# A hybrid attention and state-space layer on eight cores: x's decay product read from PSUM, CB moved ahead in the scan, and a round's six conv chunks in even parts behind attention's units

## The edit

In the scan the decay product reads the transposed x straight from bank 3, ScalarE copies x ahead of the exponential, CB of all four blocks goes into banks 4 to 7 at the start, and B's transposes go through banks 3 and 2 in two lots; both masks and copies have four buffers. In attention a unit of a full tile is followed by three matmuls of x, so that a round's six chunks are spread evenly over its 16 units, and z takes banks 6, 4, 5, 7. The dt projection comes ahead of q and k, and what follows from dt moves from attention into q and k. The out projection waits for m by chunk; the first two FFN groups start on the first half of the columns; the last part of the down projection goes block by block for both halves; PLE's second product comes after its gate.

```diff
-V0, QK0, DT0, XZ0, G0, PA0, PB0, OUT0, UP0, DN0, PG0, PLE0, PG1 = 0, 2, 6, 7, 19, 23, 25, 29, 31, 43, 49, 50, 51
+V0, DT0, QK0, XZ0, G0, PA0, PB0, OUT0, UP0, DN0, PG0, PLE0, PG1 = 0, 2, 3, 7, 19, 23, 25, 29, 31, 43, 49, 50, 51
...
+def _dn_blk(half, kg):
+    return DN0 + (2 * half + kg if kg < 2 else 4 + half)
...
-            self.xat = {8: (1, 4, 7), 4: (0, 2, 3), 5: (0, 2, 4)}[self.nu]
+            nu = self.nu
+            self.xto = [24 * (k + 1) // nu for k in range(2 * nu)]
+            self.xid = {}
+            for c in range(5):
+                self.xid[1 + min(k for k in range(2 * nu) if self.xto[k] >= 8 * (c + 1))] = c
...
-        bm_tm = [scr_b(4096 + i * 1024, 512) for i in range(2)]
-        cbm = [scr_b(6144 + i * 1024, 512) for i in range(2)]
-        xtm = [scr_b(8192 + i * 1024, 512) for i in range(2)]
-        xwb = [scr_b(10240 + i * 1024, 512) for i in range(2)]
+        bm_all = scr_b(4096, 2048)
+        bm_tm = [bm_all[:, i * 512:(i + 1) * 512] for i in range(4)]
+        cbm = [scr_b(8192 + i * 1024, 512) for i in range(4)]
+        xtm = [xtw[3][:, i * 256:(i + 1) * 256].bitcast(BF16) for i in range(2)]
+        xwb = [xtw[3][:, 512 + i * 256:768 + i * 256].bitcast(BF16) for i in range(2)]
...
+        ZBANK = (6, 4, 5, 7)
...
+            def x_mm(T, r, i0, i1):
+                for i in range(i0, i1):
+                    cc, kc = 6 * r + i // 8, i % 8
+                    ps = bank(6 + cc % 2)[:, 0:T.ncol]
+                    if kc == 0:
+                        w.wait_ge(*C.at('w_in', T.w0 + _x_blk(cc // 3)))
+                        w.wait_ge(*C.room('ps%d' % (6 + cc % 2), 'x_mm', T.n, cc))
+                    ins = e.matmul(ps, lhsT=wblk(T, _x_blk(cc // 3))[:, kc, cc % 3 * 128:cc % 3 * 128 + 128], rhs=hT[:, kc, 0:T.ncol],
+                                   start=(kc == 0), stop=(kc == 7))
+                    if kc == 7:
+                        ins.then_inc(*C.inc('x_mm', T.n, cc))
+                        C.also('w_used', T.w0 + _x_blk(cc // 3), of=('x_mm', T.n, cc))
...
-                        if k % T.nu in T.xat:
-                            x_mm(T, 3 * (2 * r + k // T.nu) + T.xat.index(k % T.nu))
-                        if r == 0 and k == 2:
-                            decays(T)
-                        if r == 0 and k == 5:
-                            dt_turned(T)
+                        x_mm(T, r, T.xto[k - 1] if k else 0, T.xto[k])
...
 # scan, TensorE
+                def trb(j):
+                    w.wait_ge(*C.room('ps%d' % (3 - j), 's_trb', T.n, j))
+                    ins = None
+                    for b in range(2 * j, min(2 * j + 2, T.nb)):
+                        for g in range(4):
+                            ins = e.transpose(out=bankb(3 - j)[0:nt, (b % 2) * 512 + g * 128:(b % 2) * 512 + (g + 1) * 128],
+                                              in_=R1[:, 16 + g, cols(T, b)], identity=identb)
+                    ins.then_inc(*C.inc('s_trb', T.n, j))
...
                 cb(0)
+                if T.nb > 1:
+                    cb(1)
                 stage1(0)
+                for b in range(2, T.nb):
+                    cb(b)
+                for j in range((T.nb + 1) // 2):
+                    trb(j)
                 for p in range(np_):
                     if p + 1 < np_:
                         stage1(p + 1)
                     for cc in range(16 // np_ * p, 16 // np_ * (p + 1)):
                         gate(cc)
                     stage2(p)
-                    if p % 4 == 1 and p // 4 + 1 < T.nb:
-                        cb(p // 4 + 1)
...
 # out projection, FFN and down, TensorE
-                w.wait_ge(*C.at('m_add', T.n, 7))
...
+                        for kc in range(8):
+                            w.wait_ge(*C.at('m_add', T.n, kc))
+                            ins = e.matmul(bank(bk_)[0:T.bs, :], lhsT=mT[:, kc, b * 128: b * 128 + T.bs], rhs=wv[:, kc, 0:512],
+                                           start=(kc == 0), stop=(kc == 7))
...
+                    w.wait_ge(*C.at('norm_h', T.n, 'ffn', 1))
+                    for cg in range(2):
+                        up(T, cg, 0, 256)
+                        norm_tr(T, 'ffn', 2 + cg)
+                    w.wait_ge(*C.at('norm_h', T.n, 'ffn', 3))
+                    for cg in range(2):
+                        up(T, cg, 256, 512, False)
...
+                for b in range(T.nb):
+                    part(0, 2, b)
+                    if b >= 2:
+                        norm_tr(T, 'ple', b - 2)
+                    part(1, 2, b)
...
 # attention and scan, ScalarE
+                        if k in T.xid:
+                            x_id(T, 6 * r + T.xid[k])
...
+                    x_id(T, 6 * r + 5)
+                    x_silu(T, 6 * r)
+                    x_silu(T, 6 * r + 1)
+                    z_silu(T, 4 * r)
+                    x_silu(T, 6 * r + 2)
+                    x_silu(T, 6 * r + 3)
+                    z_silu(T, 4 * r + 1)
+                    x_silu(T, 6 * r + 4)
+                    z_silu(T, 4 * r + 2)
+                    x_silu(T, 6 * r + 5)
+                    z_silu(T, 4 * r + 3)
...
+                    w.wait_ge(*C.at('s_trx', T.n, p))
+                    w.wait_ge(*C.room('xtm%d' % i, 's_xtm', T.n, p))
+                    e.activation(out=xtm[i][0:nt, :], in_=bankb(3)[0:nt, 0:512], func=AF.Copy).then_inc(*C.inc('s_xtm', T.n, p))
...
 # scan, VectorE
-                    e.tensor_tensor(out=xwb[i][0:nt, :].rearrange("p (h d) -> p h d", h=8), in0=xtm[i][0:nt, :].rearrange("p (h d) -> p h d", h=8),
+                    e.tensor_tensor(out=xwb[i][0:nt, :].rearrange("p (h d) -> p h d", h=8),
+                                    in0=bankb(3)[0:nt, 0:512].rearrange("p (h d) -> p h d", h=8),
                                     in1=exo[0:nt, b, 32 + 8 * g:40 + 8 * g].unsqueeze(2).to_broadcast([nt, 8, 64]), op=ALU.mult).then_inc(
-                                        *C.inc('s_xw', T.n, p))
+                                        *C.inc('s_xw', T.n, p, frees=('s_trx', T.n, p)))
```

More of the change, by code:

```diff
@@ L385, in values, with dt_proj @@
                     C.also('w_used', T.w0 + V0 + half, of=('v_mm', T.n, i))
+            def dt_proj(T):
+                wv = weights(T, DT0)
+                w.wait_ge(*C.room('ps7', 'p_pre', 'dt_mm', T.n))
+                for b in range(T.nb):
+                    ins = mm_tm(e, bank(7)[0:T.bs, b * 32:(b + 1) * 32], wv, hT, b, T.bs, 8, 32)
+                ins.then_inc(*C.inc('p_pre', 'dt_mm', T.n))
+                C.also('w_used', T.w0 + DT0, of=('p_pre', 'dt_mm', T.n))
             def qk_ss(T, c):
@@ L409, in qk @@
                         qk_ss(T, c - 1)
+                    if c == 7:
+                        decays(T)
+                    if c == 9:
+                        dt_turned(T)
                     if c >= 10 and T.kv_out:
@@ L412, in qk @@
                 qk_ss(T, 15)
[L413 to L418, removed]
                 if T.kv_out:
@@ L560, in stage1 @@
                     ins.then_inc(*C.inc('s_ex', T.n, p, frees=('s_rhs', T.n, p)))
[L561 to L564, removed]
                 def stage2(p):
@@ L659, in out_proj, with up @@
                     scan_state(T)
-                for b in range(max(0, T.nb - 2), T.nb):
-                    norm_tr(T, 'ffn', b)
-            def ffn(T):
[L664 to L671, removed]
+            def up(T, cg, c0, c1, start=True):
+                for v in range(2):
+                    wv = weights(T, UP0 + cg // 2)
+                    bk_ = 2 * (cg % 3) + v
+                    if start:
+                        w.wait_ge(*C.room('ps%d' % bk_, 'u_mm', T.n, cg, v))
+                    for kc in range(8):
+                        ins = e.matmul(bank(bk_)[:, c0:c1], lhsT=wv[:, kc, v * 256 + cg % 2 * 128:v * 256 + cg % 2 * 128 + 128],
+                                       rhs=hT[:, kc, c0:c1], start=(start and kc == 0), stop=(kc == 7), skip_group_check=True)
+                    if c1 == T.ncol:
+                        ins.then_inc(*C.inc('u_mm', T.n, cg, v))
+                        C.also('w_used', T.w0 + UP0 + cg // 2, of=('u_mm', T.n, cg, v))
@@ new lines, in ffn @@
+            def ffn(T):
+                if T.nb == 1:
+                    norm_tr(T, 'ffn', 0)
+                    w.wait_ge(*C.at('norm_h', T.n, 'ffn', 0))
+                else:
+                    w.wait_ge(*C.at('norm_h', T.n, 'ffn', 1))
[5 more added lines that the diff above has]
+                        up(T, cg, 256, 512, False)
+                for cg in range(0 if T.nb == 1 else 2, 24):
+                    up(T, cg, 0, T.ncol)
@@ new lines, in down, with part @@
+            def down(T):
+                def part(half, kg, b):
+                    bk_ = DBANK(half, b)
+                    wv = weights(T, _dn_blk(half, kg))
+                    w.wait_ge(*C.at('gu', T.n, 8 * kg + 7))
+                    if kg == 0:
+                        w.wait_ge(*C.room('ps%d' % bk_, 'down_mm', T.n, half, 2, b))
```

(116 more changed lines are left out.)

123 lines of the change are left out of this document (59 added, 64 removed).

## What the kernel has to compute

```python
h = rmsnorm(x); q, k, v, z, xbc, dt_raw, gates = split(h @ w_in)
ya = band_attention(rmsnorm(q), rmsnorm(k), v, rel_bias)      # own chunk of 64 and 8 before it
xs, bm, cm = split(silu(causal_conv4(xbc))); dt = softplus(dt_raw + dt_bias)
# scan over chunks, per group g and head r; acs = cumsum(dt * a)
cb = einsum('bign,bjgn->bijg', cc, bc)
y  = einsum('bijg,bijgr,bjgrp->bigrp', cb, decay, dt * xs) + (cc . h) * exp(acs)
wj = exp(last - acs) * dt * xs
h  = h * exp(last) + einsum('bjgn,bjgrp->bgrpn', bc, wj)
yb = rmsnorm((y + d_skip * xs) * silu(z))
x += (gate_a * (ya @ w_proj_a) + gate_b * (yb @ w_proj_b)) @ w_out
x += (gelu(conv3(u_g)) * conv3(u_v)) @ w_down                  # u = rmsnorm(x) @ w_up
x += sigmoid(rmsnorm(x) @ w_ple_gate) * (pe @ w_ple)
```

## The kernel as it stood

| | before |
|---|---|
| median of 3 runs (lowest to highest) | 4915.1 us (4891.15 to 5034.45) |
| profiled execution, its time; span | 4882.13 us; 4880.6 us |
| busy: PE, DVE, ACT, POOL | 79%, 55%, 47%, 17% |
| mean granted TensorE clock, core 3 | 0.910 |
| chain that ended last | PE 60%, DVE 13%, issue 10%, ACT 10%, DMA 7% |

### One profiled run, no edit

One profiled execution on the slowest core, in us unless ns is written; L12 is line 12 of the kernel. 1 busy time (PEld: TensorE's weight loads), 2 busy tenths in 40 slices (PEclk: granted clock), 3 DMA queues, 4 the chain that ended last, 5 costly groups with the idle time before them and its releaser, 6 DMA issues.

```text
span 4880.6 us, 72051 instructions; the slowest of 8 cores (4860.3 to 4880.6 us)
## 1 busy us (share of the span) xinstructions
PE 3876.0 (79%) x22191; PEld 1732.4 (35%) x22191; DVE 2669.7 (55%) x5210; ACT 2315.3 (47%) x3858; POOL 829.1 (17%) x887
## 2 busy tenths in 40 slices
PE   4777777789877997789977998789977897779944
PEld 2233332334323443234423443234423343234432
DVE  2575434566546654467456654467345665476533
ACT  3543345534565335544455345644455345654342
POOL 1041200312003110122103110122003121041111
PEclk9989988899998998999988999989999998989956
DMA  7747971134311452123421343123411344123457
GB/s 159 164 95 185 212 192 50 59 104 161 113 63 55 145 170 95 63 78 139 161 79 47 137 147 103 70 78 134 156 65 57 106 155 148 59 70 134 142 193 249
DMA packets 97665, 584.57 MB, mean 120 GB/s; under 512 B 11844, under 2 KB 15888, under 8 KB 43152
## 3 DMA queue, kind: packets, MB, share of 16 engines
q1 hardware_dynamic: 72912, 478.79, 28.5%
q0 software_dynamic: 24384, 101.18, 10.2%
HBM read 555.33 MB, written 79.88 MB: 130 GB/s over the span
## 4 chain that ended last, share of the span: by engine, by line
PE 60%; DVE 13%; issue 10%; ACT 10%; DMA 7%; DVEq 0%; ACTq 0%; POOL 0%; SPq 0%; POOLq 0%
PE PS L345 37%; PE PS L352 12%; DVE SCR L1175 4%; DMA wsl<-wall 3%; ACT R L837 2%; ACT SCR L857 2%; PE PS L454 1%; DVE R L1154 1%; DMA wsl<-wscr 1%; PE PS L435 1%; ACT SCR L916 1%; PE PS L550 1%; PE PS L553 1%; DVE SCR L1238 1%; ACT SCR L756 1%
## 5 line engine op out<-in xcount | busy, mean ns | idle before, releaser
L345 PE MATMUL PS<-hT,wsl 128*128 128x512 bf16 (+1 forms) x8640 | 1897.1, 373 | 193.6 <-DVE xhalo L1183 87.0
L345 PEld LDWEIGHTS PS<-hT,wsl 128*128 128x128 bf16 x8640 | 783.8, 102 | 1150.4 <-issue 393.5
L1327 DVE SCALAR_TENSOR_TENSOR SCR<-PS,cst_sb,SCR 128x511 f32<-128x511 f32 (+3 forms) x864 | 557.8, 689 | 170.0 <-ACT SCR L969 167.4
L1175 DVE SCALAR_TENSOR_TENSOR SCR<-PS,cst_sb,SCR 128x511 f32<-128x511 f32 (+5 forms) x648 | 444.6, 687 | 264.3 <-ACT SCR L857 234.0
L969 ACT ACTIVATE SCR<-PS,cst_sb 128x512 f32<-128x512 f32 (+1 forms) x432 | 314.4, 733 | 351.7 <-PE PS L345 348.1
L1543 POOL TENSOR_TENSOR R<-SCR 128x512 bf16<-128x512 f32 (+1 forms) x216 | 250.4, 1159 | 1032.0 <-ACT SCR L975 1028.6
L756 ACT ACTIVATE SCR<-xt 128x1024 bf16<-128x1024 f32 (+1 forms) x66 | 69.7, 1057 | 701.2 <-DVE xt L1306 360.3
L837 ACT ACTIVATE R<-PS 128x1024 bf16<-128x1024 f32 (+2 forms) x488 | 310.8, 660 | 167.3 <-PE PS L435 161.2
L454 PE MATMUL PS<-R,vb 128*64 128x512 bf16 (+2 forms) x976 | 167.9, 332 | 259.3 <-DVE R L1154 232.7
L352 PE MATMUL PS<-wsl,R 128*128 128x512 bf16 (+1 forms) x1584 | 353.7, 385 | 17.9 <-DMA wsl<-wall 12.1
L1154 DVE TENSOR_TENSOR R<-R,Et 128x512 bf16<-128x512 bf16 (+2 forms) x320 | 125.7, 396 | 380.0 <-ACT R L837 377.5
(11 more groups left out here) (192 smaller groups left out, 5267.8 us busy)
## 6 DMA issues: line engine op xcount, KB each, us to landing
wsl<-wscr SPq DMA_DIRECT2D x336, 1024.0 KB, 5.0
wsl<-wscr SPq DMA_DIRECT2D x64, 768.0 KB, 4.2
wsl<-wall POOLq DMA_DIRECT2D x42, 1024.0 KB, 13.5
wscr<-wsl SPq DMA_DIRECT2D x42, 1024.0 KB, 11.0
R<-xp SPq DMA_DIRECT2D x32, 512.0 KB, 8.0
xt<-xp POOLq DMA_DIRECT2D x32, 512.0 KB, 6.5
yp<-xt POOLq DMA_DIRECT2D x32, 512.0 KB, 8.6
wsl<-wall POOLq DMA_DIRECT2D x8, 768.0 KB, 10.0
```

The lines of the kernel that those rows point to most:

```text
L345: ins = e.matmul(out, lhsT=wv[:, kc, c:c + 128], rhs=srcT[:, kc, c0:c0 + ncol], start=(kc == 0), stop=(kc == nk - 1))
L1175: e.scalar_tensor_tensor(out=acc[:, s:N], in0=ps[:, 0:N - s], scalar=K('cw', cc * 4 + tap), in1=acc[:, s:N], op0=ALU.mult, op1=ALU.add).th ...
L1327: e.scalar_tensor_tensor(out=acc[:, s:N], in0=ps[:, 0:N - s], scalar=K('fw', chn * 3 + tap), in1=acc[:, s:N], op0=ALU.mult, op1=ALU.add).t ...
```

## Expected

TensorE was taken to bound most stretches, elsewhere waiting on VectorE or ScalarE chains; about 52 us a tile over eight tiles, the first with less, a quarter taken off, is 310 us: 4915 less 310 gives 4605 us, range 4470 to 4760.

## On the chip

The edit saved 5.2% of the run time.

The changed kernel takes 0.9476 of the time of the kernel before, 95% interval 0.9419 to 0.9533. The median of its four runs is 4701.1 us (4642.6 to 4860.9), against 4974.8 us (4891.2 to 5045.6) for the kernel before over four runs.

The account below looks back on a forecast made before the run.

Parts of the forecast that it names:

- For the scan: Scan: reading PSUM for the decay product and CB ahead together save 30 us a tile.
- attention's new order: Attention: even parts of x shorten the bias product's wait, separate z banks most of the last tap's; 15 us a tile.
- all the rest: Dt's chain, by-chunk wait, split first groups, down's block order: some 10 us a tile, less 3 for new weight stalls.
- The quarter: Whole sum over eight tiles: a quarter taken off the gain for waits that move elsewhere.
- 18.1 us a tile of waits on the mask: Scan: CB ahead takes away four waits, 18.1 us in sum, part of that VectorE's same lag.
- The step that failed first: Scan's decay product: reading PSUM saves 0.8 to 1.7 us in each of 16 steps, 14 to 28 us a tile.
- the step of 4.36 us: Scan: steps in which TensorE is not held are 4.36 us apart, against 6.50 with a slow decay product.
- The other side that the prediction feared: Scan and attention: VectorE's six operations stay the scan's limit, only CB waits less half won; 4840 us, within 2%: 0.08.

## Afterwards

### Why the prediction's time held though two of its steps did not

The prediction said 4605 us, 4470 to 4760, from 52 us a tile with a quarter taken off for waits that move elsewhere, 39 us in each of eight tiles. The changed kernel took 4643 to 4649 us in the two runs compared, and the gain was 246 us by the spans, 31 a tile. The time was held; its terms were not. For the scan it had 30 us a tile and 19 came, for attention's new order 15 and about 2 were lost, for all the rest 7 and 13 came. The quarter, which no row gave, covers the difference, and part of the closeness is luck of the base: the sum started from 4915 us, and from the 4882 us of the profiled execution the same gain leads to 4572.

The main cause is CB ahead in the scan: the product of C and B of all four blocks is made at the start, so that its mask no longer stands in VectorE's queue behind a step while TensorE waits for it. With CB, its mask and B's transposes alone put back, the kernel took 4772 to 4791 us, and its scan 884 us instead of 744, where the kernel before had 895. The prediction counted 18.1 us a tile of waits on the mask and held part of them for VectorE's lag, to be won by the other edit. They were worth 17.5 us a tile by themselves (140 over eight tiles, of the 246): 16 us of waits, and a slower TensorE behind each. The profile shows the granted clock of the scan at 0.87 with them and 1.00 without, and a pair of matmuls at 1.06 us behind a wait of 5.45 us against 0.60 later; these are the two levels of the clock, 1.2 and 2.4 GHz. By the Trainium skill's page "TensorE: Matmul & The Clock Gate", section "What's actually happening", the low clock is the default state and activity releases it; the trace agrees, with the slow pair behind the stop and the fast one further on.

The step that failed first: "reading PSUM should save 0.8 to 1.7 us in each of 16 steps", 14 to 28 us a tile, leaving the scan "just above TensorE's own pace". The product itself did fall from 1.53 to 0.69 us. But it had been slow only because it ran beside GpSimd's right-hand side, and once it got out of the way the next VectorE operation with two SBUF inputs, the multiplication of the decays by CB, started with the right-hand side: 0.71 us became 1.75. The two together rose from 2.24 to 2.44 us a step. With the product alone moved back to SBUF the scan took 792 us, so the source is worth 6 us a tile with CB ahead. Without CB ahead it and the earlier copy of x are worth 1.3 together (895 against 884 us in all). The scan stopped at 5.89 us a step, not near 4.36; it comes to 4.37 when GpSimd's right-hand sides of three blocks in four are left out, and the kernel then takes 4521 to 4532 us. By the Trainium skill's page "SBUF — State Buffer", section "SBUF: two separate sides", VectorE and GpSimd share a pair of ports that one instruction holds whole, and on VectorE's side operations with two SBUF inputs ask for it. The trace agrees: the operation that takes 0.69 us alone ends 0.56 us after GpSimd's, and the one with a PSUM input takes 0.69 us beside GpSimd's decay of the state. It could be read from the trace of the kernel before, in the product's durations (shortest, median, longest, ns) and in what GpSimd did beside it:

```profile
L1232 DVE TENSOR_TENSOR SCR<-SCR,exo x64: 691/1273/2436, 2598.3 to 4399.4; 128x512 bf16<-128x512 bf16 x64
```

```profile
3187.11 2.42 DVE L1232 TENSOR_TENSOR SCR<-SCR,exo 128x512 bf16<-128x512 bf16 x1 [0.88 <-ACT SCR L920]
...
3193.59 1.88 POOL L1501 TENSOR_TENSOR SCR<-hmask,aHL 64x1024 bf16<-64x1024 bf16 x1
3193.60 2.42 DVE L1232 TENSOR_TENSOR SCR<-SCR,exo 128x512 bf16<-128x512 bf16 x1 [0.88 <-ACT SCR L920]
```

An operation that takes 2.42 us and whose shortest record is 0.69 is not slow but blocked, and what it is blocked by, the right-hand side that starts with it, stays. Nor did the step of 4.36 us stand for a step without the slow product, as the prediction took it: the product of 3187.11 took its 2.42 us in that very step, between TensorE's matmuls of 3187.28 and 3191.64.

The second that failed: 15 us a tile for attention, by spreading a round's six x chunks evenly behind its units (even parts) and giving z banks of its own. A unit is one score, exp, bias and PV; a head pair has 8 of them in most tiles and 4 in a sequence's first tile. With the old order put back alone the kernel took 4628 to 4631 us, no slower, and its attention was 15 us shorter in all. The waits did shrink (30.6 to 13.4 us for the bias product in an 8-unit tile), though the one behind the end of a pair grew from 4.7 to 9.5. But before and after, a middle round of tile 5 takes 41 us, here before (start and end, length, TensorE busy, its weight loads, VectorE, ScalarE, GpSimd, granted clock, DMA share, GB/s):

```profile
3070.00:3111.00 41.00, 30.03 (x177) 11.37 (x176) 18.98 (x44) 25.46 (x39) 1.19 (x6) 0.96 0.19 65
```

and after:

```profile
2925.00:2966.00 41.00, 33.85 (x178) 10.68 (x176) 19.63 (x44) 25.25 (x40) 1.19 (x6) 0.88 0.19 65
```

Most of the waits became slower matmuls: TensorE is busy for 33.9 us instead of 30.0 at a clock of 0.88 instead of 0.96. Over the six tiles of 8 units and all cores the new order has 12 us less of standing still a tile than the old one put back, and 7.6 us more of work at the slower clock: 5 us are left of the 15. In the two tiles of 4 units a round has the same x work in half the units, and even parts cost about 20 us a tile; the changed kernel waits there 16.3 us for the taps within the parts and 10.4 more ahead of z, by the waits of tile 4 (us in total, times, longest):

```profile
PE PS L488 <- DVE xhalo L1257: 16.3, 15, 2.5
...
PE PS L356 <- DVE xhalo L1257: 10.4, 4, 2.6
```

With the old order put back these waits were 6.7 and 9.1 us, and TensorE was busy for 101 us of the stretch instead of 110, at a clock of 0.94 instead of 0.89. So the loss in these tiles too is about half waits and half slower matmuls.

What was sized too low: moving dt's chain (softplus, sums and logarithm) out of attention, waiting for m by chunk, the split first FFN groups and the block order of down and PLE, together 10 us a tile less 3. With dt's chain and attention's order both put back the kernel took 4672 us, with the order alone put back 4630: 42 us, 5 a tile, from the first round of each tile, 50 us against 39. And in the kernel with both put back all that is neither attention nor scan is 66 us shorter than in the kernel before, 8 a tile, for the four other edits together; no run parts them. So 13 us a tile came where 7 were forecast, and made up for some of what scan and attention lacked. That part of the sum agreed by terms that cancel, not by each.

The other side that the prediction feared, that VectorE stays the scan's limit and only half of the CB waits are won, came true in its first half, with 80.3 us busy of 88; it cost 120 us of gain but not the gain, since the CB waits and the clock were worth twice what that case allowed for.

### What to carry to other kernels

An operation of VectorE that takes 2.4 us where its like takes 0.7 beside a GpSimd operation is waiting, and giving it another source helps little if another of the same kind stands next in line; look at what starts with GpSimd's instruction, or take that instruction away. A matmul stream that stops for several microseconds pays twice, so moving a small product ahead of a loop to take away a few long stops can be worth more than shortening every step; filling many short ones may only stretch the matmuls. A sum over stages of one tile should also be made for the tiles of another shape.

### What the runs showed of the hardware

The blocking goes both ways: with the product in SBUF, GpSimd's right-hand side took 2.33 us instead of 1.88. And a round of attention with the same instructions does not always run at the same granted clock: single rounds ran at 0.96 in 41 us and at 0.88 in 44 us in two kernels that differed only ahead of them, yet over 48 such rounds each kernel had 41.6 to 42.9 us at 0.91 to 0.94. One round is no measure of an order; what sets its clock was not tried.
